# An attention projection in another unit order: queries and keys first, values last, scores two units sooner

### What does this kernel compute?

```python
proj = (xn @ w_in).reshape(B, L, G, 3, ATT_HEADS, ATT_DH)
for gi, (w, d) in enumerate(ATT_GROUPS):
    q = proj[:, :, gi, 0].astype(jnp.float32)
    kv = proj[:, :, gi, 1:]
    if kv_caches is None:
        o, m, l = dilated_band_prompt(q, kv[:, :, 0], kv[:, :, 1], d, w // d, slopes[gi])
        new_kv.append(kv[:, -min(w, L):])
    else:
        o, m, l = dilated_gather_decode(q, kv, kv_caches[gi], d, w // d, slopes[gi])
        new_kv.append(kv)
...
wts = jnp.stack(ls) * jnp.exp(m_all - jnp.max(m_all, axis=0))
o = jnp.einsum('gblh,gblhe->blhe', wts, jnp.stack(outs)) / jnp.sum(wts, axis=0)[..., None]
return o.reshape(B, L, D_MODEL).astype(xn.dtype) @ w_out, new_kv
```

### Which lines change?

The nine units of a quad come in the order query and key of group 0, 1 and 2, then the three values. Scores begin at the seventh unit of a quad instead of the ninth, everything that follows them moves by two units with them, decode begins two units sooner (its first steps behind the last two units of its own quad), and the tail has seven slots, n = 36 to 42. The first value step of an even pair comes four slots behind its score instead of two, because the value rows come last. All values share one buffer, so VectorE waits for the turn of the value before it ahead of the two last units.

```diff
+QUAD_UNITS = ((0, 0), (0, 1), (1, 0), (1, 1), (2, 0), (2, 1), (0, 2), (1, 2), (2, 2))
+ROW_UNITS = (1, 3, 5, 6, 7, 8)
...
             for quad in range(4):
-                for g in range(3):
-                    for kind in range(3):
-                        c = (g * 3 + kind) * D + quad * UC
-                        units.append(wi[:, :, c:c + UC])
+                for g, kind in QUAD_UNITS:
+                    c = (g * 3 + kind) * D + quad * UC
+                    units.append(wi[:, :, c:c + UC])
...
-                at = 8 + 9 * (pair // 2) + 4 * (pair % 2)
-                for block, (score, turn, value) in enumerate(((0, 1, 2), (1, 3, None), (2, 4, 5))):
+                at = 6 + 9 * (pair // 2) + 4 * (pair % 2)
+                for block, (score, turn, value) in enumerate(((0, 1, 2 if pair % 2 else 4), (1, 3, None), (2, 4, 5))):
...
+        def row_at(m):
+            return 6 * (m // 9) + ROW_UNITS.index(m % 9) if m >= 0 and m % 9 in ROW_UNITS else None
+        def decode_at(n):
+            return divmod(n - 7, 9) if n >= 7 else None
         def out_k_at(n):
-            return {38: 0, 39: 1, 40: 2, 41: 3, 43: 4, 44: 5}.get(n)
+            return {37: 0, 38: 1, 39: 2, 40: 3, 41: 4, 42: 5}.get(n)
...
# ScalarE
-                    if s == 8:
+                    if s == 7:
                         new_rows(quad, 0)
...
-                scaled(18)
+                scaled(20)
                 row_out(23)
-                for n in range(36, 45):
+                for n in range(36, 43):
...
# VectorE
                     dve.wait_ge(unit_done, u0 + n + 1)
+                    if s in (7, 8):
+                        dve.wait_ge(row_turned, row_at(n))
...
# TensorE
                 def values(j):
-                    pe.wait_ge(pt_ready, j + 1)
+                    pe.wait_ge(pt_ready, probs[0])
...
-                    if n and (n - 1) % 3:
+                    if row_at(n - 1) is not None:
                         turn_rows(n - 1)
...
-                for n in range(36, 45):
-                    held = VALUE[n] is not None and VALUE[n] % 3 == 2
+                for n in range(36, 43):
+                    step = n - 34
+                    held = VALUE[n] is not None and SCORE[n] is not None and (VALUE[n] % 3 > 0) == (SCORE[n] % 3 > 0)
                     if SCORE[n] is not None and not held:
                         scores(SCORE[n])
...
-                    decode(3, n - 36, (0,) if n >= 43 else (0, 1))
+                    decode(3, step, (0,) if step >= 7 else (0, 1))
```

More of the change, by code:

```diff
@@ L333, in block_of @@
             return sc[j % 3 > 0][:, :, j % 3 == 2, :]
+        def row_at(m):
+            return 6 * (m // 9) + ROW_UNITS.index(m % 9) if m >= 0 and m % 9 in ROW_UNITS else None
+        def decode_at(n):
+            return divmod(n - 7, 9) if n >= 7 else None
         def out_k_at(n):
-            return {38: 0, 39: 1, 40: 2, 41: 3, 43: 4, 44: 5}.get(n)
+            return {37: 0, 38: 1, 39: 2, 40: 3, 41: 4, 42: 5}.get(n)
         def scores_in(i):
             late = (pair_at[ATT_SUB, "out"] + 1) % 2
-            return mix[:, 2:4, 0:3 * P] if i <= 18 else acc[:, 2 * late:2 * late + 2, 0:3 * P]
+            return mix[:, 2:4, 0:3 * P] if i <= 20 else acc[:, 2 * late:2 * late + 2, 0:3 * P]
         dbias = tatt[:, 6 * P:6 * P + 2 * AH].rearrange("p (x h) -> p x h", x=2)
@@ L420, in att_rows @@
             def att_rows(m):
-                quad, g, kind = m // 9, m % 9 // 3, m % 3
-                sp.wait_ge(row_evac, 2 * (m // 3) + kind)
+                quad = m // 9
+                g, kind = QUAD_UNITS[m % 9]
+                sp.wait_ge(row_evac, row_at(m) + 1)
                 cols = slice(quad * UC, (quad + 1) * UC)
@@ L443, in _ @@
                         cache_piece(0, 0, n - 3)
-                    elif n >= 17 and (n + 1) % 9 < 3:
-                        quad, g = (n + 1) // 9 - 1, (n + 1) % 9
+                    elif n >= 15 and (n + 3) % 9 < 3:
+                        quad, g = (n + 3) // 9 - 1, (n + 3) % 9
                         if g == 0:
@@ L450, in _ @@
                         cache_piece(0, 1, n - 7)
-                    elif n >= 21 and (n - 3) % 9 < 3:
-                        quad, g = (n - 3) // 9 - 1, (n - 3) % 9
+                    elif n >= 19 and (n - 1) % 9 < 3:
+                        quad, g = (n - 1) // 9 - 1, (n - 1) % 9
                         if g == 0:
@@ L456, in _ @@
                     for m in range(34, 36) if n == 39 else range(n - 5, min(n - 4, 34)):
-                        if m >= 0 and m % 3:
+                        if row_at(m) is not None:
                             att_rows(m)
@@ L795, in row_out @@
                 def row_out(n):
-                    quad, g, kv = n // 6, n // 2 % 3, n % 2
+                    quad, kv, g = n // 6, n % 6 // 3, n % 3
                     par = quad % 2
@@ L867, in new_rows @@
                 def new_rows(quad, kv):
-                    act.wait_ge(row_evac, 6 * quad + 5 + kv)
+                    act.wait_ge(row_evac, 6 * quad + 3 + 3 * kv)
                     if quad:
@@ L887, in att_mixer @@
                         hi(u0 + n + 2)
-                    if quad:
-                        decode(quad - 1, s)
+                    if decode_at(n):
+                        decode(*decode_at(n))
                     if n and SCORE[n - 1] is not None and SCORE[n - 1] % 3 == 0:
                         scaled(SCORE[n - 1])
-                    if n and (n - 1) % 3:
-                        row_out(2 * ((n - 1) // 3) + (n - 1) % 3 - 1)
-                    if s == 8:
+                    if row_at(n - 1) is not None:
+                        row_out(row_at(n - 1))
+                    if s == 7:
                         new_rows(quad, 0)
@@ L899, in att_mixer @@
                         turned_out(TURN[n])
-                    if quad:
-                        decode_scaled(quad - 1, s)
+                    if decode_at(n):
+                        decode_scaled(*decode_at(n))
                     if rows_whole(SCORE[n]):
                         exps(SCORE[n])
-                scaled(18)
+                scaled(20)
                 row_out(23)
-                for n in range(36, 45):
+                for n in range(36, 43):
                     if rows_whole(SCORE[n]):
                         exps(SCORE[n])
-                    decode(3, n - 36)
+                    decode(3, n - 34)
                     if n == 36:
@@ L914, in att_mixer @@
                         act.wait_ge(dpv_read, 6)
-                    decode_scaled(3, n - 36)
+                    decode_scaled(3, n - 34)
                     if rows_whole(SCORE[n]):
@@ L921, in att_mixer @@
                         turned_out(TURN[n])
-                    if n == 43:
+                    if n == 41:
                         hi(uo + 2)
@@ L1378, in att_mixer @@
                         inverse(SCORE[n - 1])
-                    if quad:
-                        decode(quad - 1, s)
+                    if decode_at(n):
+                        decode(*decode_at(n))
                     if n:
                         lo(u0 + n + 2)
-                    if quad:
-                        decode_end(quad - 1, s)
-                    par, g, kind = quad % 2, s // 3, s % 3
+                    if decode_at(n):
+                        decode_end(*decode_at(n))
+                    par = quad % 2
+                    g, kind = QUAD_UNITS[s]
                     dve.wait_ge(unit_done, u0 + n + 1)
+                    if s in (7, 8):
+                        dve.wait_ge(row_turned, row_at(n))
                     if kind == 0:
@@ L1392, in att_mixer @@
                            wide(rstd_pre[:], 2), ALU.mult).then_inc(acc_read, 1)
-                    if s == 7:
+                    if s == 5:
                         dve.wait_ge(acc_read, p0 + n)
@@ L1402, in att_mixer @@
                         biased(SCORE[n])
-                inverse(18)
-                for n in range(36, 45):
+                inverse(20)
+                for n in range(36, 43):
                     if SCORE[n] is not None:
                         biased(SCORE[n])
-                    decode(3, n - 36, (0,))
+                    decode(3, n - 34, (0,))
                     if rows_whole(SCORE[n]):
                         inverse(SCORE[n])
-                    decode(3, n - 36, (1,))
+                    decode(3, n - 34, (1,))
                     if VALUE[n] is not None:
                         pv_evac(VALUE[n])
-                    decode_end(3, n - 36)
+                    decode_end(3, n - 34)
                     if 36 <= n < 42:
@@ L1519, in _ @@
                         lo(where[sub, "in"] + n + 2)
-                        if n % 9 == 4 and n > 9:
-                            sample_bias(n // 9 - 1)
+                        if decode_at(n) and decode_at(n)[1] == 4:
+                            sample_bias(decode_at(n)[0])
                     sample_bias(3)
@@ L1902, in att_mixer @@
```

(28 more changed lines are left out.)

### What did one profiled run look like?

One profiled execution on the slowest core, in us unless ns is written; L12 is line 12 of the kernel. 1 busy time (PEld: TensorE's weight loads), 2 busy tenths in 40 slices (PEclk: granted clock), 3 DMA queues, 4 the chain that ended last, 5 costly groups with the idle time before them and its releaser, 6 DMA issues.

```text
span 1812.7 us, 33165 instructions
## 1 busy us (share of the span) xinstructions
PE 1745.2 (96%) x14616; PEld 1657.8 (91%) x14616; DVE 915.2 (50%) x1011; ACT 866.3 (48%) x1012; POOL 889.5 (49%) x254
## 2 busy tenths in 40 slices
PE   8999999999979999999999969999999999999998
PEld 7989889999969999999999858999998888899998
DVE  4344445675285762424435356665243445357743
ACT  4455456434454334545545445334454555553343
POOL 4554546555315553664554403555464555454552
PEclk9999999999989999999999979999999999999999
DMA  8777864655524546774665623555668777545552
GB/s 274 244 256 277 291 233 144 201 168 168 156 93 156 173 160 201 212 215 146 182 195 170 182 57 101 180 172 181 204 209 299 255 252 276 187 161 173 171 175 88
DMA packets 306037, 346.18 MB, mean 191 GB/s; under 512 B 7847, under 2 KB 269479, under 8 KB 305887
## 3 DMA queue, kind: packets, MB, share of 16 engines
q1 hardware_dynamic: 264528, 266.59, 46.5%
q10 hardware_dynamic: 41367, 77.48, 12.1%
HBM read 299.47 MB, written 44.82 MB: 190 GB/s over the span
## 4 chain that ended last, share of the span: by engine, by line
PE 86%; DVE 5%; ACT 3%; DMA 3%; POOL 2%; issue 1%; ACTq 0%; DVEq 0%
PE acc L1558 22%; PE acc L1565 22%; PE acc L1559 21%; POOL w_lo L1450 2%; PE mix L1804 2%; DMA st<-in_state_ret_dram 1%; PE mix L1635 1%; PE mix L1715 1%; PE mix L1734 1%; PE acc L1588 1%; PE mix L1704 1%; PE acc L1596 1%; PE acc L1592 1%; PE mix L1977 1%; DMA out_dram<-st 1%
## 5 line engine op out<-in xcount | busy, mean ns | idle before, releaser
L1450 POOL TENSOR_TENSOR w_lo<-raw,w_hi 128x2048 fp32r<-128x2048 f32 (+2 forms) x185 | 796.2, 4310 | 604.9 <-ACT w_hi L487 604.9
L1558 PE MATMUL acc<-g_hi,w_hi 128*128 128x264 f32 x2544 | 636.6, 288 | 1.7 <-DVE gate L1225 1.1
L1559 PE MATMUL acc<-g_lo,w_hi 128*128 128x264 f32 x2544 | 627.3, 284 | 0.0
L487 ACT ACTIVATE w_hi<-raw 128x2048 fp32r<-128x2048 f32 (+3 forms) x260 | 456.2, 1756 | 173.4 <-PE acc L1565 72.4
L1558 PEld LDWEIGHTS acc<-g_hi,w_hi 128*128 128x128 f32 x2544 | 478.1, 188 | 9.2 <-issue 6.8
L1559 PEld LDWEIGHTS acc<-g_lo,w_hi 128*128 128x128 f32 x2544 | 480.7, 189 | 1.4
L986 DVE TENSOR_TENSOR w_lo<-raw,w_hi 128x2048 fp32r<-128x2048 f32 (+1 forms) x75 | 317.1, 4229 | 223.3 <-ACT w_hi L487 223.3
L1565 PE MATMUL acc<-g_hi,w_lo 128*128 128x264 f32 x2544 | 342.2, 285 | 0.0
L1565 PEld LDWEIGHTS acc<-g_hi,w_lo 128*128 128x128 f32 x2544 | 325.4, 188 | 2.4 <-issue 1.3
L1486 POOL TENSOR_TENSOR h_lo<-hid,h_hi 128x528 fp32r<-128x528 f32 x44 | 67.4, 1531 | 222.9 <-ACT h_hi L763 222.9
L1558 PE MATMUL acc<-h_hi,w_hi 128*128 128x264 f32 x664 | 164.1, 284 | 0.0
(11 more groups left out here) (250 smaller groups left out, 2167.7 us busy)
## 6 DMA issues: line engine op xcount, KB each, us to landing
raw<-in_w_ffn_in_dram SPq DMA_DIRECT2D x88, 1024.0 KB, 5.3
raw<-in_w_in_ret_dram SPq DMA_DIRECT2D x48, 1024.0 KB, 6.8
raw<-in_w_in_attn_dram SPq DMA_DIRECT2D x36, 1024.0 KB, 6.2
st<-in_state_ret_dram ACTq DMA_DIRECT2D x64, 512.0 KB, 6.7
out_dram<-st ACTq DMA_DIRECT2D x64, 512.0 KB, 6.8
raw<-in_w_ffn_out_dram SPq DMA_DIRECT2D x32, 768.0 KB, 4.5
raw<-in_w_ffn_out_dram SPq DMA_DIRECT2D x32, 640.0 KB, 4.6
raw<-in_w_out_ret_dram SPq DMA_DIRECT2D x16, 1024.0 KB, 8.5
```

What stands on the lines that cost most here:

```text
L487: A(w_hi[:, u % SPL, 0:size[u]], raw[:, u % RAW, 0:size[u]], ACT.Copy).then_inc(hi_split, 1)
L1450: TT(w_lo[:, u % SPL, 0:size[u]], raw[:, u % RAW, 0:size[u]], w_hi[:, u % SPL, 0:size[u]].bitcast(F32), ALU.subtract).then_inc(lo_by_pool, 1)
L1558: MM(out, wh, x_hi[:, ks[k], :], start=first and k == 0, stop=False)
L1559: MM(out, wh, x_lo[:, ks[k], :], start=False, stop=False)
```

### What were the times without the change?

| what | value |
|---|---|
| time, median of 3 runs | 1810.65 us (1809.86 to 1811.05) |
| the profiled execution's own time | 1814.77 us |
| its span in the trace | 1812.7 us |
| mean granted TensorE clock | 0.988 of full speed |
| TensorE (PE) busy over the span | 1745.2 us, 96% |
| VectorE (DVE), ScalarE (ACT), GpSimd (POOL) busy | 915.2, 866.3, 889.5 us |
| TensorE busy from 745 to 1033 us (attention units) | 284.64 of 288 us |
| TensorE busy from 1033 to 1096 us (attention tail and what follows) | 42.67 of 63 us |

### Did it help?

Change in run time: +0.44%.

The change made the kernel slower: 1819.04 us (median of 5 runs, 1817.76 to 1820.86) beside 1811.05 us (median of 5, 1809.86 to 1814.12) for the kernel before. The ratio is 1.0044, 95% interval 1.0033 to 1.0054, so about 8.0 us more.

A forecast was written before the change was run, and what follows sets the result against it. TensorE was taken to bound the 36 units, and engines waiting for one another in turn the tail; 7.2 - 9.1 + 0.6 + 2.7 + 0.4, near +2 us, gave 1813 us, range 1805.5 to 1819.5.

The forecast's parts named there:

- That little would be gained from two slots fewer: Units before the tail: 7.2 us more ahead of block 20, so it comes only 1.9 us sooner, not two slots.
- The growth of the scores' wait for ScalarE's row copies: In the 36 units: scores straight behind a row turn wait for ScalarE's two copies, about 3.5 us more in all.
- the five waits of nearly 1 us: In the units: waits of scores for ScalarE's two copies (0.60 + 0.26 us), with no value matmuls between turn and scores.
- What the tail would give back: Tail behind the units: row copies, held scores and output parts cost 0.6 + 2.7 + 0.4 us, more than the gain.
- row copies behind a longer pair of blocks: Start of the tail, ScalarE: row copies for unit 35 stand behind the longer pair of blocks, 0.6 us more.
- the hold of block 21's scores: Tail, TensorE: these scores are held behind an output part and the values of block 18, costing 2.7 us.
- output parts that follow their operand by one slot: Tail: output parts come one slot behind their operand instead of two, costing 0.4 us.
- The strongest slower way that I named: Decode: new key rows, stored one slot instead of two before use, stall all four quads by 2 us each, about 1820 us.
- The rival, that the loss lies in the units: The 36 units: work and waits moved there, 6.5 us in the trace, make the loss; no chance given.

### Why the outcome is what it is, and what the prediction had right

**The main cause.** The kernel took 1819.04 us instead of 1811.05, 8.0 us more, because the change took two slots off the tail but made the remaining seven longer in all than the nine had been. The last quad has six score blocks, 18 to 20 of its first head pair and 21 to 23 of its second. From the maxima of block 20 to the first output part behind the tail the kernel took 51.81 us, before 42.62, 9.19 us more. In those slots VectorE waits for scores, and on TensorE, whose matmuls stand in program order in these traces, other things came ahead of them. The values of block 18 need the value rows, which the new unit order makes last, so their step was put four slots behind its score, which is the first slot with scores in the tail; the turn behind them then waited 4.87 us until VectorE had copied them out of PSUM. The output parts, squeezed into consecutive slots, stood ahead of scores and of a turn, and one waited 2.04 us for its operand. With the value step one slot sooner (which also lets one block's scores go first in their slot), the output parts behind the scores and one of these parts behind the tail, the kernel took 1812.75 instead of 1819.04 us, with the same units: 6.3 of the 8.0 us lost are shown to lie in the order of the tail. How much of this is the waits and how much TensorE's lower clock behind them (0.67 of full speed in this stretch, 0.80 before) no run holds apart.

**That little would be gained from two slots fewer** was right. I reckoned that the units, where TensorE was busy 284.64 of 288 us, would take 7.2 us more before the third block's scores, and that the block would be done 1.9 us earlier instead of two slots earlier. In the trace the scores came 6.45 us later in the stage and the block was done 2.36 us earlier. The growth of the scores' wait for ScalarE's row copies, put at 3.5 us, measured 3.1 us (2.1 to 5.2); the five waits of nearly 1 us were there, 0.94 us each. This term is read from the traces of before and after; no run took it away by itself.

That these sizes agree is in part luck. The reorder has a gain of its own that the sum left out: with the new unit order alone, scores and slots where they were, the kernel took 1808.84 us, and in its trace the third block was done 2.38 us earlier in the stage than before, as early as in the changed kernel (290.46 and 290.35 us). Against that kernel the move put 8.84 us, not 7.2, in front of the scores, and the two slots fewer gained 0.11 us.

**What the tail would give back** was the step that failed, by size and by one missing term. I put it at 3.7 us: 0.6 for row copies behind a longer pair of blocks, 2.7 for the hold of block 21's scores, 0.4 for output parts that follow their operand by one slot. It measured 9.19 us: 0.86, 4.32, and 4.01 for all that came after. The hold was larger: VectorE stood idle 3.96 us in it, and the matmuls in it followed a wait of 4.95 us and ran spaced at the lower clock. Of the 4.01 us I had nearly missed all. The turn that waits for the copy of block 18's values adds 1.42, and my sum had no term for it. The output part ahead of the turn of block 22 adds 2.33; I had treated it as filling idle time, but it has to wait for an operand that comes late in the slot before, and the turn behind it waits too. In the run with the output parts behind the scores and none in that slot, this turn came 2.34 us sooner. Nor had the sum a term for TensorE's clock: between the maxima of block 20 and the first output part behind the tail TensorE was busy 31.32 us for 226 matmuls, before 26.80 us for 214.

**The time.** I said 1813 us, no change that counts, with 1805.5 to 1819.5 as range. 1819.04 lies inside by 0.46 us, which is luck: the sum gave about +2 us and the loss was 8.0, clear of the noise (ratio 1.0044, interval 1.0033 to 1.0054). Slower had 0.36 of the chances, less than no change (0.42).

**The strongest slower way that I named**, key rows that land late for the decode step that needs them, did not happen at the 2 us in each of four quads that I gave it. In the trace of the changed kernel VectorE waited for these rows once, in the first quad, and no wait of TensorE in the units is put down to it:

```profile
798.18 0.69 DVE L1340 TENSOR_TENSOR sq<-kc,mix 128x512 f32<-128x512 f32 x1 [1.40 <-DMA kc<-srow]
```

In the other three quads the same step was released by its matmuls, after 0.45 us of idle time.

**The rival, that the loss lies in the units**, is not the main cause: with the tail mended and the same units, the kernel was 1.7 us over before (ratio 1.0008, interval 0.9999 to 1.0018). Nor is it the unit order: that order alone, with nine slots and scores where they were, took 1808.84 us, 2.2 us under the kernel before. Against it the move by two units cost 10.2 us as it was made, and 3.9 us with the mended tail. Where these 3.9 us lie was not tried apart. The scores' waits for row copies are longer in the mended kernel (5.9 us beside 1.1), but in the two traces block 20 is done only 0.55 us later in the stage, and the tail behind it, with the one output part that stands behind it now (0.74 us), is 4.6 us longer; so the traces point to the tail.

### What carries over to other kernels?

Before work is taken out of a tail in which engines wait for one another and put into a stage where one engine is full, count what it costs there: here it put 8.84 us in front of the scores, and two slots fewer brought the third block 0.11 us sooner. What counts is when the next engine's input comes, not the number of slots. When slots are merged, go through each engine's program order and ask what now stands ahead of the result that another engine waits for, and what that in turn waits for: an output part that filled idle time two slots behind its operand waited 2.04 us one slot behind it. Two parts of a change are worth timing apart: here the reorder alone gained 2.2 us, and the move that it was made for lost 10.2 us.

### What did the runs show of the hardware that was not expected?

TensorE's own work took longer behind its waits. After the wait of 4.95 us the decode matmuls at 1047.38 and 1047.59 us in the timeline of after start 0.21 us apart. In the timeline of before, at 2.4 GHz, the same two instructions start 0.11 us apart:

```profile
1051.98 0.28 PE L1997 MATMUL mix<-qs,qsel 128*128 128x256 f32 x1
1052.09 0.28 PE L1995 MATMUL mix<-qs,qsel 128*128 128x256 f32 x1
```

That is about the ratio of the two levels, 1.2 and 2.4 GHz. Between 1040 and 1085 us the granted clock (the third number from the end) was 0.77 before and 0.66 after:

```profile
1040.00:1085.00 45.00, 29.29 (x223) 23.25 (x225) 23.74 (x47) 19.06 (x38) 0.29 (x1) 0.77 0.27 68
```

```profile
1040.00:1085.00 45.00, 24.17 (x158) 20.03 (x162) 19.92 (x40) 16.13 (x33) 0.30 (x1) 0.66 0.19 60
```

The Trainium skill, "TensorE: Matmul & The Clock Gate", Part 1 on the clock gate, says that the throttled clock is the default and that activity releases it; these rows agree. So in this tail a hold was paid twice, once as the wait and again in the matmuls behind it, and moving a matmul ahead could lose part of what it gained: with the output parts moved behind the scores, the twelve score matmuls of block 21 took 1.66 us where they had taken 0.94.
